# Delta rule: the four taps of a convolution issued in four schedule steps in place of two

## The chip, the cores and the metric

The kernel runs on one core of a Trainium2 chip. The metric is the device time of one execution in microseconds (us), as a median over runs. Engines are named as in the profile: PE is TensorE (matmuls), PEld its weight loads, DVE is VectorE, ACT is ScalarE, POOL is GpSimd, SP is SyncE, which issues the loads.

## The reference, cut to what matters

Two transformer blocks are computed for 512 tokens of width 1024 in float32. The change lies in the second block, in its gated delta rule with 8 heads of 128 keys and 128 values. Per head, the projections q, k, v (128 channels each) go through a causal convolution of four taps over time, channel by channel, and a SiLU:

```
qkv = silu(causal_dwconv(concat([qa, ka, va]), conv_w))     # conv_w: 4 taps per channel
out[:, t] = w0*x[:, t-3] + w1*x[:, t-2] + w2*x[:, t-1] + w3*x[:, t]
q = l2norm(q) * 128**-0.5 ;  k = l2norm(k)
# chunks of 64 tokens: a triangular system per chunk, then a scan over the 8 chunks
U = u - w @ S ;  o = qd @ S + p @ U ;  S = S * e + kd.T @ U
o = rmsnorm(o, head_norm) * silu(z)
```

The rest (attention branches, cross attention, two feed-forward parts, norms) is not touched.

## The kernel before, in words

**Products.** All large matrix products are made from weights in units of eight 128 x 128 blocks. A unit is loaded by SP into one of three `stage` buffers; ACT rounds it into `whi` (line 1449), and DVE or, in the delta-rule stage, POOL subtracts to get `wlo`. Each block is three matmuls of 128 x 512 (lines 1014, 1016, 1020: high by high, low input by high weight, high input by low weight). One schedule step `mm` holds two blocks, so six matmuls; a projection of a head is four `mm` steps and one `ev` step, in which DVE moves the sum from PSUM to SBUF. The `feed` of the unit after next is put into the order at the first `mm` step of each unit.

**The order.** A generator per job yields lists of steps; `mix` (line 297) takes one step from each generator in turn, `par` (line 316) puts step i of a job with n steps at place (i + 0.5) / n and merges the jobs by these places. `settle` (line 910) writes the resulting order down once, and every engine's program walks it in that order and waits on semaphores for what it needs. An engine never overtakes: an instruction that waits holds back all that stands behind it on its engine. A step that yields an empty list takes a place and issues nothing.

**A turn of the head loop** (`block2`, line 795). In turn h, `par` merges three jobs:
- `gdn_scan(h-1)` (line 775), 24 steps: three empty ones, then for each chunk n the step w(n) (from n = 1: PE multiplies the state, DVE subtracts into `cuu`) and s(n) (PE uses `cuu` for the state and the output, DVE updates the state `cs`), then the output's norm (oa_mm is the sum of squares on PE) and its gate.
- `gdn_prep(h)` (line 744), 13 steps: the triangular system, by P1, Y1, ... P5, Y5. P(n) is a product on PE that DVE masks into `gP`; Y(n) is two products on PE that DVE subtracts from X and Y (for n = 5 from Y alone). P(n+1) needs X of step n, Y(n) needs `gP` and the Y before. The key and value transpositions ride on the steps of P2 and P3. Its last step, `gp_uw`, multiplies Y by the values and the keys and needs the last Y. `gX`, `gY`, `gP`, `gL`, `gD`, `gRk` and `gRv` are all parts of the tile `ya`.
- `gdn_proj(h+1)` (line 691), 45 steps: by `mix`, 20 steps of the products k, q, v, z (k0 to k3 and an eviction, and so on) alternate with 25 steps of a chain: convolution of k, the sigmoids and SiLU products of v and z of the head before, convolution of q, sigmoids and SiLU of k and q, norm of k (square on ACT, sum k_mm on PE, root on ACT, product on DVE), convolution of v, norm of q. Each convolution waits with empty steps until its projection has been evicted.

Places in a full turn, from these counts: s2 0.312, w3 0.354, q3 0.367, s3 0.396, w5 0.521, v2 0.544, s5 0.562, w6 0.604, s6 0.646, z1 0.722, s7 0.729, Y4 0.731, z2 0.767, k_mm 0.789, P5 0.808, z3 0.811, k norm on DVE 0.833, first step of v's convolution 0.878, Y5 0.885, oa_mm 0.896, its second step 0.900, `gp_uw` 0.962.

Turn 0 has no scan; turns 1 to 6 have all three jobs; in turns 7 and 8 no convolution is left. The first head's `gdn_proj(0)` runs before the loop, mixed with the decay scalars.

**The convolution** is four DVE operations of 128 x 512: a TENSOR_SCALAR for the first tap (line 2080) and three SCALAR_TENSOR_TENSOR (called at line 2083, recorded at the helper's line 1820), each waiting for the one before. Before the change, the step with part 0 issues the first two and the step with part 1 the last two. DVE's additions and products of two tensors are recorded at line 1817, POOL's at line 2277, PE's small products at line 969 and transpositions at line 972.

Of the kernel before, what the change touches and what calls it, by code (L numbers as in the profile page):

```python
# [115 lines left out]
class Hand:  # L116
# [5 lines left out]
    def up(self, name, *keys, by=1):  # L122
        sem = SEM.get(name, name)
        n = self.k.count[sem] = self.k.count[sem] + by
        for key in keys:
            self.k.values[name, key] = n
        self.tail = name, n
        return self.k.sem(sem), by
# [9 lines left out]
class Kernel:  # L138
# [15 lines left out]
    def at(self, name, key):  # L154
        return self.sem(name), 1 if self.first else self.values[name, key]
# [132 lines left out]
def st(kind, what, *uses):  # L288
    return kind, what, uses
# [7 lines left out]
def mix(*parts):  # L297
    parts = list(parts)
    while parts:
        for p in list(parts):  # L300
            if (s := next(p, None)) is None:
                parts.remove(p)
            else:
                yield s
# [61 lines left out]
class Schedule:  # L366
# [324 lines left out]
    def gdn_proj(self, h):  # L691

        k, s = self.k, h % 2
        done = set()
        ce = [0]

        def silus(*items):
            us = []
            for e, (n, g, buf, ref) in enumerate(items):
                us.append(Use(f"ce{e}", [("silu", (n, g))]))  # L700
            yield [st("sig", (items, us), *us), st("tables", None)]
            for e, (n, g, buf, ref) in enumerate(items):
                yield [st("silu", (n, g, buf, e))]

        def later(g):
            return silus(("v", g, k.g3[g % 2]["v"], ("conv", ("v", g))), ("z", g, k.gz[g % 3], ("dve_ev", ("w_in_2", 3072 + 128 * g, 0))))
        if h == 8:
            yield [x for s_ in later(7) for x in s_]
            for _ in range(5):
                yield []  # L710
            return

        def products():
            for n in "kqv":
                j, x = "qkv".index(n), CX[n]
                yield from self.proj("w_in_2", 128 * (8 * j + h), k.cx[x][:, 3:3 + T], Use(f"cx{x}", [("conv", (n, h))]), "mix2")
                done.add(n)
            yield from self.proj("w_in_2", 3072 + 128 * h, k.gz[h % 3][:], Use(f"gz{h % 3}", [("gs_oz", h)]), "mix2")

        freed = {"q": [("pe_qk", h), ("gp_qd", h)], "k": [("pe_ktr", h)], "v": [("pe_vtr", h)]}  # L720

        def conv(n):
            while n not in done:
                yield []
            u = Use(f"g{n}{s}", freed[n])
            yield [st("conv", (n, h, 0, u), u)]
            yield [st("conv", (n, h, 1, None))]

        def unit(n, g):
            b = k.g3[s][n][:]  # L730
            return self.norm(("l2" + n, h), b, None, b, ("silu", (n, h)), k.cf("ones"), 1.0, g)

        def chain():
            yield from conv("k")
            if h:
                yield from later(h - 1)
            yield from conv("q")
            yield from silus(*((n, h, k.g3[s][n], ("conv", (n, h))) for n in "kq"))
            yield from unit("k", 1.0)
            yield from conv("v")  # L740
            yield from unit("q", 128 ** -0.5)
        yield from mix(products(), chain())
# [1057 lines left out]
def vector_program(k, dve):  # L1800
# [5 lines left out]
    def free(use):  # L1806
        for ref in use.before:
            if fresh(*ref):
                dve.wait_ge(*at(*ref))

    def wait(*refs):
        for ref in refs:
            if fresh(*ref):
                dve.wait_ge(*at(*ref))
# [4 lines left out]
    def stt(out, a, s, b, op0, op1):  # L1819
        return dve.scalar_tensor_tensor(out=out, in0=a, scalar=s, in1=b, op0=op0, op1=op1)  # L1820
# [252 lines left out]
    def conv(n, h, part, use):  # L2073
        j = "qkv".index(n)
        o, cx, c = k.g3[h % 2][n][:], k.cx[CX[n]], 8 * j + h
        w = [k.vec("conv_w_2", 24 * x + c) for x in range(4)]
        if part == 0:
            free(use)
            wait(("dve_ev", ("w_in_2", 128 * c, 0)))
            dve.tensor_scalar(o, cx[:, 0:T], w[0], None, ALU.mult).then_inc(*up("conv", (n, h, 0)))  # L2080
        for x in ((1,), (2, 3))[part]:
            dve.wait_ge(*at("conv", (n, h, x - 1)))
            stt(o, cx[:, x:x + T], w[x], o, ALU.mult, ALU.add).then_inc(*up("conv", (n, h, x), *([(n, h)] if x == 3 else [])))

# [90 lines left out]
    for kind, a in k.order:  # L2175
# [56 lines left out]
        elif kind == "conv":  # L2232
            conv(*a)
        elif kind == "gp_kk":
            prep_lt(*a)
        elif kind == "gp_xy":
            prep_xy(*a)
        elif kind == "gp_qd":
            prep_qd(*a)
        elif kind == "gp_rk":  # L2240
            prep_rk(*a)
        elif kind == "gp_rv":
            prep_rv(*a)
        elif kind == "gp_P":
            prep_P(*a)
        elif kind == "gp_Y":
            prep_Y(*a)
        elif kind == "gc_w":
            scan_u(*a)
        elif kind == "gc_s":  # L2250
            scan_s(*a)
        elif kind == "final":
            final()
        elif kind == "fence":
            for e in ("pe", "act", "pool"):
                if k.tails.get((a, e)):
                    name, n = k.tails[a, e]
                    dve.wait_ge(k.sem(name), n)
            k.tails[a, "dve"] = hand.tail
# [262 lines left out]
```

## Time and profile before

| | us |
|---|---|
| median of 3 runs (lowest to highest) | 2336.55 (2335.95 to 2339.43) |
| the profiled execution | 2336.14 |
| its span, first to last instruction | 2334.4 |
| PE / DVE / ACT / POOL busy | 2252.7 / 1155.1 / 892.9 / 427.7 |

The profiled execution took 1.74 us more than its span. Busy shares are averages over the whole span; for a part of the kernel the windows and the timeline are read. The matmuls are pipelined, so a row of PE can reach past the start of the next one; distances are best taken from start to start.

### The profile page before, as it was taken

Reading aid. Unit: us, or ns where it says so; the run is one execution under the profiler, and the core shown is the slowest. Engines: PE = TensorE matmul, PEld = TensorE weight load, DVE = VectorE, ACT = ScalarE, POOL = GpSimd, SP = SyncE. Lnnn points to the kernel's source line nnn. Section 1 sums busy time; section 2 is a strip of 40 time slices with the busy share of each in tenths; the row PEclk is TensorE's granted clock in tenths of the full one; section 3 lists DMA queues with packets and bytes.
Section 4 is the critical chain, followed back from the end, with each engine's and each line's share of the span. In section 5 each row is a group of like instructions: output and inputs, shape, how many; then the busy total and the mean of one; then the engine's idle time right before and its main releaser. Section 6 shows DMA issues by size and latency. Waiting matters only on the chain.

```text
span 2334.4 us, 32701 instructions
## 1 busy us (share of the span) xinstructions
PE 2252.7 (97%) x13058; PEld 1796.4 (77%) x13058; DVE 1155.1 (49%) x1956; ACT 892.9 (38%) x1428; POOL 427.7 (18%) x292
## 2 busy tenths in 40 slices
PE   7999999999999999999999999999999999999998
PEld 5766777888888888777777777777688988888886
DVE  6444554444544445565666522665445445435444
ACT  5444565223322223434444442444434434222223
POOL 1222221001201102444444332000011001101001
PEclk9999999999999999999999999999999999999999
DMA  5212212332333223311121113222132512333332
GB/s 183 76 42 90 65 55 74 98 99 92 98 97 102 92 98 94 99 63 46 46 81 39 46 64 126 73 73 91 55 99 91 163 37 91 99 100 93 99 98 82
DMA packets 58359, 198.96 MB, mean 85 GB/s; under 512 B 6736, under 2 KB 6864, under 8 KB 57952
## 3 DMA queue, kind: packets, MB, share of 16 engines
q1 hardware_dynamic: 58208, 196.86, 26.4%
q8 instruction: 105, 1.72, 0.3%
q14 instruction: 46, 0.38, 0.1%
HBM read 194.67 MB, written 2.16 MB: 84 GB/s over the span
## 4 chain that ended last, share of the span: by engine, by line
PE 88%; DVE 6%; ACT 3%; issue 2%; DMA 1%; POOL 0%; SPq 0%; DVEq 0%; ACTq 0%; POOLq 0%
PE bank L1014 24%; PE bank L1020 24%; PE bank L1016 24%; PE bank L969 13%; PE bank L972 2%; DMA stage<-in_wall 1%; ACT whi L1449 1%; DVE ya L1817 0%; DVE wlo L1817 0%; DVE gk L1820 0%; ACT bdpt L1605 0%; SPq L2368 0%; DVE sbA L1817 0%; DVE sbA L1982 0%; DVE nm1tmp L1820 0%
## 5 line engine op out<-in xcount | busy, mean ns | idle before, releaser
L1014 PE MATMUL bank<-hh,whi 128*128 128x512 f32 x1680 | 689.1, 410 | 8.5 <-ACT whi L1449 8.5
L1020 PE MATMUL bank<-hh,wlo 128*128 128x512 f32 x1680 | 658.7, 392 | 2.1 <-DVE wlo L1817 2.1
L1016 PE MATMUL bank<-hl,whi 128*128 128x512 f32 x1680 | 656.8, 391 | 0.0
L1817 DVE TENSOR_TENSOR wlo<-stage,whi 128x1024 fp32r<-128x1024 f32 x260 | 342.5, 1317 | 295.1 <-ACT whi L1449 294.6
L1449 ACT ACTIVATE whi<-stage 128x1024 fp32r<-128x1024 f32 x340 | 357.1, 1051 | 330.8 <-PE bank L1020 318.5
L1014 PEld LDWEIGHTS bank<-hh,whi 128*128 128x128 f32 x1680 | 317.1, 189 | 79.0 <-issue 8.4
L1020 PEld LDWEIGHTS bank<-hh,wlo 128*128 128x128 f32 x1680 | 316.3, 188 | 72.8 <-DVE wlo L1817 4.6
L1016 PEld LDWEIGHTS bank<-hl,whi 128*128 128x128 f32 x1680 | 317.4, 189 | 64.3 <-issue 5.1
L2277 POOL TENSOR_TENSOR wlo<-stage,whi 128x1024 fp32r<-128x1024 f32 x80 | 191.4, 2393 | 422.7 <-ACT whi L1449 422.7
L1817 DVE TENSOR_TENSOR x<-bank,x 128x512 f32<-128x512 f32 x80 | 55.3, 691 | 153.0 <-PE bank L1020 153.0
L2277 POOL TENSOR_TENSOR acc<-acc,sqb 128x512 f32<-128x512 f32 x41 | 54.4, 1326 | 317.1 <-ACT sqb L1462 316.5
L1016 PE MATMUL bank<-u1l,whi 128*128 128x512 f32 x256 | 99.6, 389 | 0.0
L1020 PE MATMUL bank<-u1h,wlo 128*128 128x512 f32 x256 | 99.6, 389 | 0.0
L1014 PE MATMUL bank<-u1h,whi 128*128 128x512 f32 x256 | 99.6, 389 | 0.0
L2277 POOL TENSOR_TENSOR u1l<-f1t,u1h 128x512 fp32r<-128x512 f32 x32 | 41.4, 1293 | 265.1 <-ACT u1h L1547 265.1
L2277 POOL TENSOR_TENSOR u2l<-f2s,u2h 128x512 fp32r<-128x512 f32 x22 | 28.4, 1292 | 299.7 <-ACT u2h L1556 299.7
L969 PEld LDWEIGHTS bank<-ya 64*64 64x64 f32 (+1 forms) x2048 | 58.6, 137 | 32.1 <-issue 16.4
L969 PE MATMUL bank<-ya 64*64 64x64 f32 (+2 forms) x2048 | 72.1, 231 | 5.9 <-DVE ya L1817 5.8
L1016 PE MATMUL bank<-u2l,whi 128*128 128x512 f32 x176 | 68.6, 390 | 0.0
L1547 ACT ACTIVATE u1h<-f1t 128x512 fp32r<-128x512 f32 x32 | 20.2, 631 | 126.6 <-DVE f1t L1817 126.6
L1020 PE MATMUL bank<-u2h,wlo 128*128 128x512 f32 x176 | 68.5, 389 | 0.0
L1014 PE MATMUL bank<-u2h,whi 128*128 128x512 f32 x176 | 68.5, 389 | 0.0
(367 smaller groups left out, 3437.9 us busy)
## 6 DMA issues: line engine op xcount, KB each, us to landing
stage<-in_wall SPq DMA_DIRECT2D x340, 512.0 KB, 3.5
band<-in_toep SPq DMA_DIRECT2D x16, 256.0 KB, 4.4
x<-in_xT SPq DMA_DIRECT2D x8, 256.0 KB, 5.4
fb<-rowsf SPq DMA_DIRECT2D x8, 256.0 KB, 3.8
gbc<-rows SPq DMA_DIRECT2D x8, 256.0 KB, 3.3
gbc<-rowsc SPq DMA_DIRECT2D x16, 128.0 KB, 3.7
out_y<-fout SPq DMA_DIRECT2D x8, 256.0 KB, 2.4
memx<-in_memT SPq DMA_DIRECT2D x1, 1024.0 KB, 8.7
```

What stands on the lines that cost most here:

```text
L969: return pe.matmul(out, w, r, start=start, stop=stop, skip_group_check=True)
L972: return pe.transpose(out, in_, k.cf("ident"))
L1014: pe.matmul(o, wh, hi, start=j == 0, stop=False)
L1016: pe.matmul(o, wh, lo, start=False, stop=False)
L1020: i = pe.matmul(o, wl, hi, start=False, stop=end)
L1449: act.activation(k.whi[u % NSPLIT][:], k.stage[u % NSTAGE][:], ACT.Copy).then_inc(*up("whi", u))
L1547: act.activation(k.u1[0][:, a["t"] % 16, :], a["b"][:], ACT.Copy).then_inc(*up("sp_hi", ("u1", a["t"])))
L1817: return dve.tensor_tensor(out, a, b, op)
L2277: return pool.tensor_tensor(out, a, b, op)
```

## The change

A convolution yields four steps, one for each tap, in place of two; the DVE program issues one operation in each of them. Order, operands and number of the operations are as before.

```diff
@@ gdn_proj, conv @@
             u = Use(f"g{n}{s}", freed[n])
             yield [st("conv", (n, h, 0, u), u)]
-            yield [st("conv", (n, h, 1, None))]
+            for x in range(1, 4):
+                yield [st("conv", (n, h, x, None))]
@@ vector_program, conv @@
             dve.tensor_scalar(o, cx[:, 0:T], w[0], None, ALU.mult).then_inc(*up("conv", (n, h, 0)))
-        for x in ((1,), (2, 3))[part]:
+        else:
+            x = part
             dve.wait_ge(*at("conv", (n, h, x - 1)))
             stt(o, cx[:, x:x + T], w[x], o, ALU.mult, ALU.add).then_inc(*up("conv", (n, h, x), *([(n, h)] if x == 3 else [])))
```

## Rows read from the trace of the kernel before

**Rows 1.** The page: busy time and share of each engine, then POOL's weight split.
```profile
PE 2252.7 (97%) x13058; PEld 1796.4 (77%) x13058; DVE 1155.1 (49%) x1956; ACT 892.9 (38%) x1428; POOL 427.7 (18%) x292
...
L2277 POOL TENSOR_TENSOR wlo<-stage,whi 128x1024 fp32r<-128x1024 f32 x80 | 191.4, 2393 | 422.7 <-ACT whi L1449 422.7
```

**Rows 2.** Windows: length, busy time (instructions) by engine, granted clock, DMA; one, five turns.
```profile
1111.53:1159.40 47.87, 45.49 (x488) 35.21 (x488) 30.80 (x59) 20.57 (x30) 20.55 (x14) 1.00 0.18 56
1063.66:1303.01 239.35, 227.41 (x2441) 176.07 (x2441) 154.04 (x291) 102.97 (x146) 102.69 (x70) 1.00 0.17 56
```

**Rows 3.** Waits of PE in one turn: us in total, times, longest.
```profile
PE bank L969 <- DVE cuu L1817: 1.4, 2, 1.1
PE bank L969 <- DVE ya L1817: 0.7, 1, 0.7
```

**Rows 4.** Timeline (start, us, engine, line, operation, count, idle before) around s2.
```profile
1127.37 1.47 POOL L2277 TENSOR_TENSOR gz<-gz,ce 128x512 f32<-128x512 f32 x1
...
1127.73 1.66 DVE L1820 SCALAR_TENSOR_TENSOR gk<-cx,vecs,gk 128x512 f32<-128x512 f32 x1
...
1129.97 0.27 DVE L1817 TENSOR_TENSOR cuu<-cu,bank 64x128 f32<-64x128 f32 x1
...
1130.39 0.46 PE L969 MATMUL bank<-cuu,ckd 128*128 128x128 f32 x2 [1.12 <-DVE cuu L1817]
```

**Rows 5.** Timeline, PE at s6 of the same turn.
```profile
1146.95 0.46 PE L969 MATMUL bank<-cuu,ckd 128*128 128x128 f32 x2 [0.29 <-DVE cuu L1817]
```

**Rows 6.** Timeline from Y4 (1151.70) to gp_uw (1159.40), then POOL's next operation.
```profile
1151.70 0.69 PE L969 MATMUL bank<-ya 64*64 64x64 f32 x32
...
1152.33 0.50 PE L1014 MATMUL bank<-hh,whi 128*128 128x512 f32 x1
1152.44 0.75 DVE L1817 TENSOR_TENSOR ya<-ya,bank 128x256 f32<-128x256 f32 x2 [2.12 <-PE bank L969]
...
1153.82 1.02 PE L969 MATMUL bank<-sqb,cft 128*128 128x512 f32 x2
...
1156.32 0.69 DVE L1820 SCALAR_TENSOR_TENSOR gk<-gk,sqb 128x512 f32<-128x512 f32 x1 [0.33 <-ACT sqb L1491]
...
1157.75 0.48 DVE L2080 TENSOR_SCALAR gv<-cx,vecs 128x512 f32<-128x512 f32 x1
...
1159.40 2.13 PE L969 MATMUL bank<-ya 64*64 64x128 f32 x32 [0.71 <-DVE ya L1817]
...
1161.60 1.28 POOL L2277 TENSOR_TENSOR ya<-ya,gz 128x512 f32<-128x512 f32 x1 [10.39 <-DVE ya L1820]
```

**Rows 7.** Timeline from P2 (1132.40) to s3 (1135.56).
```profile
1132.40 0.68 PE L969 MATMUL bank<-ya 64*64 64x64 f32 x16
...
1133.87 0.48 PE L1014 MATMUL bank<-hh,whi 128*128 128x512 f32 x1
...
1135.12 0.29 DVE L1817 TENSOR_TENSOR cuu<-cu,bank 64x128 f32<-64x128 f32 x1
...
1135.56 0.46 PE L969 MATMUL bank<-cuu,ckd 128*128 128x128 f32 x2
```

**Rows 8.** Timeline, PE: turn 0's Y4, gp_uw, next key product; a later turn's key product.
```profile
1006.81 0.70 PE L969 MATMUL bank<-ya 64*64 64x64 f32 x32
...
1014.44 2.18 PE L969 MATMUL bank<-ya 64*64 64x128 f32 x32 [1.68 <-DVE ya L1817]
...
1020.53 0.69 PE L969 MATMUL bank<-gk 128*64 128x64 f32 x16
...
1163.91 0.69 PE L969 MATMUL bank<-gk 128*64 128x64 f32 x16
```

**Rows 9.** Windows (columns as in rows 2) around three stretches in which PE idles.
```profile
1012.00:1020.00 8.00, 6.32 (x56) 4.46 (x56) 3.70 (x7) 2.74 (x7) 0.00 (x0) 0.79 0.00 0
1389.00:1397.00 8.00, 5.30 (x22) 3.77 (x21) 0.00 (x0) 2.44 (x3) 4.69 (x2) 1.00 0.25 73
1638.00:1649.00 11.00, 8.26 (x40) 3.78 (x38) 8.45 (x36) 5.48 (x18) 0.00 (x0) 0.69 0.01 1
```

## The prediction

> **What bounds the kernel now.** I read the page's busy shares first: PE is busy 97% of the span [rows 1]. Only the delta-rule stage of the second block is touched, so next come windows over that stage: five turns of its head loop take 239.35 us, 47.87 each, and in one turn PE is busy 45.49 us and DVE 30.80 [rows 2]. PE bounds a turn too, and what the change can win is PE's idle 2.38 us a turn. The waits of PE in that turn name it: 1.4 us in two waits for `cuu` and 0.7 us in one for `ya` [rows 3]. The timeline shows them. The scan's second state product starts 1.12 us late, because `cuu` (0.27 us) stood on DVE behind a convolution operation (gk, 1.66 us, lengthened while POOL multiplied gz for 1.47 us) and the prep's subtractions behind it [rows 4]. The same wait at chunk 6 is 0.29 us [rows 5]. At the end of the turn `gp_uw` starts 0.71 us late, since its last `ya` operand follows two operations on gv [rows 6].
>
> **What the change moves.** No instruction is added or removed: each convolution still has one TENSOR_SCALAR and three SCALAR_TENSOR_TENSOR on DVE. What changes is the list of steps. `gdn_proj` has 45 steps in a full turn: 20 of products and 25 of the chain, alternating, so the last product step is the 39th, at (38+0.5)/45 = 0.86 of the turn, and the last projection matmuls (z3) stand at 0.81. With three convolutions of four steps, the chain has 31 and the list 51: z3 falls to 36.5/51 = 0.72. `par` places `gdn_scan` (24 steps) and `gdn_prep` (13) as before, so against them every product step of PE is pulled forward and the end of the turn is left without any. With the matmul steps go the weight units: ACT's split, POOL's low half and SP's next load are issued at the first step of each product. These keep their cover: a unit is split a whole product ahead, a product now takes 10 of 51 steps, some 9.4 us, and the longer half of a split, POOL's, takes 2.39 us [rows 1]. I cost them at nothing; without that cover a product would wait up to those 2.39 us for its low weights. The sigmoids on ACT and their products on POOL move the other way, the value and gate pair from 0.344 to 0.382 of the turn, the key and query pair from 0.567 to 0.657, and on POOL the third split now comes ahead of the value product. Their users still come later (the value transposition at 0.50, the k square at 0.775 on ACT), so these cost nothing as well; if one were late, PE would stand at the transposition or at k_mm.
>
> Working the two lists through gives these places, with one projection step of six matmuls at 1152.33 to 1153.82 = 1.49 us [rows 6].
>
> 1. Turn's start to the state product s3. Products q0 to q3 each move one gap ahead: q0 before s1, q1 before the prep's Y1, q2 between w2 and s2, q3 before P2. So the convolution operation no longer delays s2: minus 1.12 [rows 4], and one product step more lies ahead of s2: plus 1.49. But nothing is left between w3 and s3. Before, PE ran q3 there from 1133.87, while DVE worked through the `gP` product, two products on the transposed keys and then `cuu` at 1135.12; s3 came at 1135.56, 3.16 after P2 at 1132.40 [rows 7]. That distance is DVE's and stays. So PE waits some 1.6 us at s3, in place of 1.12 at s2, and behind it in PE's queue stand v0, Y2 and w4, on which DVE waits next. Net at s3: **+0.37**.
> 2. s3 to Y4. Two product steps (z2, z3) come in from the tail: +2.98. s6 now has z1 in front of it: -0.29 [rows 5]. s5 loses its cover and stands right behind w5, as s6 did: +0.29. Sum **+2.98**.
> 3. Y4 to `gp_uw`. Before: 1151.70 to 1159.40, 7.70 us, with z2, k_mm, P5, z3, Y5 and oa_mm on PE [rows 6]. After, z2 and z3 are gone. P5 follows Y4 directly and must wait for DVE's X half: 0.74 to the start of the pair, about 0.38 for its first half, 0.15 to PE, together 1.27 after Y4's start. P5 takes 0.61 to the next start (I take it as Y4's step, 1151.70 to 1152.33, near enough). Then k_mm, which stood ahead of P5, and from there the chain is what it was: 2.50 us to the k norm on DVE (1153.82 to 1156.32), 0.65 for that norm, then gv's first two operations and the last Y: 1.65 (1157.75 to 1159.40) [rows 6]. This order stays, since one gv operation followed by another is the same work in two steps. Sum 1.27 + 0.61 + 2.50 + 0.65 + 1.65 = 6.68, so **-1.02**: of the 2.98 us taken out, only 1.02 shows. The rest is PE waiting, about 2.2 us ahead of `gp_uw`, where 0.71 was, with the q norm's sum and the next turn's first key product queued behind it.
>
> A full turn: 0.37 + 2.98 - 1.02 = **+2.33 us**. Turns 1 to 6 run all three lists: 14.0. Turn 0 has no scan: its tail was 7.63 us (1006.81 to 1014.44) [rows 8], now 6.68, with the two product steps ahead of it: +2.0. Turns 7 and 8 hold no convolution. In the first head's own pass, ahead of turn 0, k_mm falls behind z3; DVE's chain there is the same, so I take nothing, between -1 and +1. Sum **+16.0 us**.
>
> **The clock.** A longer wait has a second price. In turn 0 PE idled 1.68 us before `gp_uw`; from there to the next turn's first key product it took 1014.44 to 1020.53 = 6.09 us, against 1159.40 to 1163.91 = 4.51 behind a wait of 0.71 [rows 6, 8]. The difference of 1.58 us is the granted clock, which averaged 0.79 over the eight microseconds there, so part of the time on its lower level of 1.2 GHz [rows 9]. Of three stretches with long idles, two show such a fall (from 1012 and from 1638) and one does not (from 1389), although PE was busy only 5.30 of its 8 us [rows 9]. Nothing in the rows fixes it, so between none and all of the six full turns I take four: 4 x 1.58 = **+6.3**. Turn 0 pays it already.
>
> **Sum.** The profiled execution took 2336.14 us, 1.74 beyond its span and 0.41 under the median of 2336.55. 2336.55 + 16.0 + 6.3 = **2358.9 us**, 1.0% slower.
>
> **A rule weighed.** The gk row is 1.66 us long and ends after POOL's gz, while the gv operation that meets no POOL work takes 0.48 [rows 4, 6]; POOL stood idle 10.39 us over the whole tail [rows 6]. The Trainium skill, page "SBUF — State Buffer", section "SBUF: two separate sides", says that a VectorE operation with two SBUF inputs and a GpSimd operation exclude each other for the whole instruction. The row agrees. By it, single steps would not shorten a convolution that meets POOL, and whatever stands behind that one operation still waits; the third rival is this.
>
> **The rivals.**
> - *The clock stays up.* Same sum without the 6.3: 2352.6. For it: the idle at 1389 kept full clock. Against: turn 0's wait is at the very same instruction and is shorter than the one I expect.
> - *The tail gains and the middle holds: faster.* Place: DVE in the scan. If PE's products find the tail's chain finished, because pulling the key chain's operations apart lets `gk`'s square, norm and so Y5 come earlier, the waits of 1.12, 0.29 and 0.71 go and nothing replaces them: -2.1 x 6 = -12.7, and turn 0's 1.68 too: 2322. It decides at k_mm: if this product starts before Y4 rather than behind P5, the change wins. Against it: in the new list the k square is at 0.775 and k_mm at 0.814 of the turn, where P5 is at 0.808, so k_mm is later, not earlier.
> - *POOL holds a convolution step in front of `cuu`.* The first gq step now stands between the value product and `cuu` of chunk 5. If POOL's split or sigmoid products run then, it lasts as POOL does (1.47 [rows 4]) in place of 0.48: +1.0 at s5, six times: 2365. Against: those POOL operations depend on q3's end and should be through some 4 us before.
> - *Half of it is hidden.* If the 1.6 us at s3 and the tail overlap with drains and weight loads that I count twice, and the clock stays, little is left: +4 or less, 2340.
>
> **How the numbers follow.** Forecast (tail wait and some clock loss) 0.52; clock up 0.26; POOL 0.06; these are slower. Half hidden 0.09, the same. Faster 0.07. A measurement of this kernel tells about 0.2%, 4.7 us, from no change, so slower 0.84, same 0.09, faster 0.07. Low end: clock up, with the tail's two estimated terms (1.27, 0.65) and s3's net each 0.4 smaller per turn: 2352.6 - 7 = 2345. High end: all six turns lose clock (9.5) and half the POOL case: 2336.55 + 16 + 9.5 + 5 = 2367. Within the slower cases alone that is the range as well.
>
> **What the changed profile would show.** PE's wait for `cuu` of 1.12 at s2 gone, with gk's operations at 0.48 and 0.75 since POOL's gz comes later; a wait of about 1.5 at the `cuu` right behind the transposed keys; P5 about 0.65 behind Y4 for `ya`; `gp_uw` waiting some 2.1 for `ya`, with gv operations just before on DVE; turns of about 50.2 us (51.8 with the clock down); the granted clock under 1.00 behind some of these waits. DVE, ACT and POOL busy times per turn stay, except that DVE loses some blocked time. I am wrong if z3 still stands behind P5, if PE idles under 2.4 us a turn, or if a product waits for `wlo`.

## The result, and the profile after

The changed kernel takes 2366.52 us (median of 4 runs, 2365.9 to 2380.73) where the kernel before takes 2336.25 (4 runs beside it, 2335.36 to 2339.43): a ratio of 1.0141, 95% interval 1.0122 to 1.016. By this ratio, in which all four runs have their weight, the long one of 2380.73 too, it is 1.4% slower; the medians alone stand 1.3% apart. The forecast was 1.0% slower, 2358.9 us. Its high end of 2367 lies just above the median of 2366.52, and below 1.0141 x 2336.55 = 2369 and the longest run. The direction was right, the size too small.

The profiled execution took 2366.69 us with a span of 2364.9, 30.5 more than before. The page's busy line answers to [rows 1]:

```profile
span 2364.9 us, 32701 instructions
...
PE 2264.9 (96%) x13058; PEld 1806.2 (76%) x13058; DVE 1140.2 (48%) x1956; ACT 894.2 (38%) x1428; POOL 423.8 (18%) x292
```

The counts are the same. DVE is busy 14.9 us less (its convolutions meet POOL less often), yet the kernel is slower, and PE, with the very same matmuls, is busy 12.2 us longer. That points to the clock for part of the loss.

Windows of three turns, from one `gp_uw` to the next (columns as in [rows 2]):

```profile
1072.50:1123.89 51.39, 46.77 (x489) 36.20 (x489) 28.64 (x59) 20.70 (x30) 20.27 (x14) 0.97 0.15 52
1123.89:1176.81 52.92, 48.30 (x488) 37.26 (x488) 28.46 (x59) 20.79 (x30) 19.99 (x14) 0.94 0.15 51
1176.81:1226.61 49.80, 45.17 (x489) 35.24 (x489) 28.61 (x59) 20.70 (x30) 20.09 (x14) 1.00 0.16 54
```

Three lengths stand where one stood. The turn at clock 1.00 takes 49.80, so the schedule alone costs 49.80 - 47.87 = 1.93 us a turn. The other two lengths are 1.59 and 3.12 longer at a lower mean clock: within such a turn the granted clock drops from its level of 2.4 GHz to that of 1.2 GHz for 3.41 or 6.83 us by the trace. Such a stretch is called a fall below. What PE waits for in the second of these turns answers to [rows 3]:

```profile
PE bank L970 <- DVE ya L1818: 2.6, 2, 2.1
PE bank L970 <- DVE cuu L1818: 1.8, 2, 1.5
```

The timeline of a turn at full clock shows where the 1.5 is. Around s2 and s3, against [rows 4, 7]:

```profile
1194.63 0.27 DVE L1818 TENSOR_TENSOR cuu<-cu,bank 64x128 f32<-64x128 f32 x1
1194.83 0.74 DVE L1821 SCALAR_TENSOR_TENSOR gk<-cx,vecs,gk 128x512 f32<-128x512 f32 x1
...
1195.77 0.38 PE L970 MATMUL bank<-cuu,ckd 128*128 128x128 f32 x2
...
1197.70 0.68 PE L970 MATMUL bank<-ya 64*64 64x64 f32 x16
...
1200.42 0.29 DVE L1818 TENSOR_TENSOR cuu<-cu,bank 64x128 f32<-64x128 f32 x1
...
1200.86 0.46 PE L970 MATMUL bank<-cuu,ckd 128*128 128x128 f32 x2 [1.50 <-DVE cuu L1818]
```

`cuu` for s2 no longer stands behind a gk operation of 1.66 us, and s2 (1195.77) waits for nothing. But s3 (1200.86) waits 1.50: it comes 3.16 us behind P2 (1197.70), the same distance as in [rows 7], and the product step that filled it is gone. Then the end of the turn, against [rows 6]:

```profile
1219.91 0.69 PE L970 MATMUL bank<-ya 64*64 64x64 f32 x32
...
1221.13 0.68 PE L970 MATMUL bank<-ya 64*64 64x64 f32 x16 [0.53 <-DVE ya L1818]
...
1221.74 1.13 PE L970 MATMUL bank<-sqb,cft 128*128 128x512 f32 x2
...
1224.35 0.69 DVE L1821 SCALAR_TENSOR_TENSOR gk<-gk,sqb 128x512 f32<-128x512 f32 x1 [2.00 <-ACT sqb L1492]
1224.95 0.48 DVE L2081 TENSOR_SCALAR gv<-cx,vecs 128x512 f32<-128x512 f32 x1
1225.47 0.75 DVE L1821 SCALAR_TENSOR_TENSOR gv<-cx,vecs,gv 128x512 f32<-128x512 f32 x1
1226.14 0.42 DVE L1818 TENSOR_TENSOR ya<-ya,bank 128x256 f32<-128x256 f32 x1
...
1226.61 2.99 PE L970 MATMUL bank<-ya 64*64 64x128 f32 x32 [2.07 <-DVE ya L1818]
```

From Y4 (1219.91) to `gp_uw` (1226.61) it is 6.70 us, 7.70 before, with two product steps fewer. P5 waits 0.53, and `gp_uw` 2.07 where it waited 0.71. The chain ahead of it is the forecast's: k_mm, the root on ACT, the norm of k, two operations on gv, the last Y. What follows this wait is shown by two windows of PE alone (length, PE busy, clock, DMA share, GB/s), behind a `gp_uw` at 1176.81 and behind the one at 1226.61:

```profile
1176.00:1186.00 10.00, 9.19 (x102) 1.00 0.00 0
1226.00:1236.00 10.00, 9.39 (x61) 0.66 0.00 0
```

The same wait of 2.07 and the same order of work behind it, and once the clock stays at 2.4 GHz, once it averages 0.66, two thirds of the stretch on the level of 1.2 GHz: 61 matmuls are done in place of 102.

One more place lost time, ahead of turn 0. In the first head's own pass, from 946 us on, PE's rows of the kernel before show the sums of squares of k and q with a step of six projection matmuls between them (the first of the six is shown); the first line is a small product that opens the pass, the second POOL's SiLU product on the key:

```profile
946.51 1.06 PE L969 MATMUL bank<-cft,ya 16*128 16x16 f32 x8 [2.22 <-DVE ya L1820]
...
967.67 1.74 POOL L2277 TENSOR_TENSOR gk<-gk,ce 128x512 f32<-128x512 f32 x1
...
974.35 1.12 PE L969 MATMUL bank<-sqb,cft 128*128 128x512 f32 x2 [0.76 <-ACT sqb L1516]
974.91 0.79 PE L1014 MATMUL bank<-hh,whi 128*128 128x512 f32 x1
...
977.50 1.12 PE L969 MATMUL bank<-sqb,cft 128*128 128x512 f32 x2 [0.63 <-ACT sqb L1516]
...
979.94 0.69 PE L969 MATMUL bank<-gk 128*64 128x64 f32 x16
```

After, POOL, ACT and PE at the same place:

```profile
946.37 1.06 PE L970 MATMUL bank<-cft,ya 16*128 16x16 f32 x8 [2.22 <-DVE ya L1821]
...
972.79 2.38 POOL L2279 TENSOR_TENSOR wlo<-stage,whi 128x1024 fp32r<-128x1024 f32 x1 [5.24 <-ACT whi L1450]
975.13 1.26 POOL L2279 TENSOR_TENSOR gk<-gk,ce 128x512 f32<-128x512 f32 x1
976.42 0.63 ACT L1517 ACTIVATE sqb<-gk 128x512 f32<-128x512 f32 x1 [3.71 <-POOL gk L2279]
977.11 1.13 PE L970 MATMUL bank<-sqb,cft 128*128 128x512 f32 x2 [2.31 <-ACT sqb L1517]
980.25 2.08 PE L970 MATMUL bank<-sqb,cft 128*128 128x512 f32 x2 [2.02 <-ACT sqb L1517]
...
984.81 0.88 PE L970 MATMUL bank<-gk 128*64 128x64 f32 x16
```

POOL's weight split of z's first step now stands ahead of the key's SiLU product, which ran at 967.67 before and runs at 975.13 now. Nothing stands between the two sums any more. The waits are 2.31 and 2.02 in place of 0.76 and 0.63, and the second sum lasts 2.08 in place of 1.12, at the lower clock. From the pass's small product at 946.51 before, 946.37 after, to turn 0's first key product (979.94, 984.81) it is 38.44 us in place of 33.43: +5.0. Of these, 2.9 lie ahead of the key's sum (30.74 in place of 27.84 from the small product). The other 2.1 lie behind the sum of q, from which it is 4.56 to the key product in place of 2.44: there the clock stood at 1.2 GHz throughout (a window of PE alone, columns as above), in a fall of 6.83 us that the kernel before does not have.

```profile
978.40:985.20 6.80, 4.95 (x16) 0.50 0.00 0
```

### The profile page after: what moved, and what is told of

Its sections match the earlier page's. It is cut to its first block, busy times and chain, and to the rows that moved or that the text cites. A ratio compares the mean times of both kernels' runs of the same rounds, so it can differ in the third digit from the quotient of the medians.

```text
span 2364.9 us, 32701 instructions
## 1 busy us (share of the span) xinstructions
PE 2264.9 (96%) x13058; PEld 1806.2 (76%) x13058; DVE 1140.2 (48%) x1956; ACT 894.2 (38%) x1428; POOL 423.8 (18%) x292
## 4 chain that ended last, share of the span: by engine, by line
PE 88%; DVE 5%; ACT 3%; issue 2%; DMA 1%; POOL 1%; SPq 0%; DVEq 0%; ACTq 0%; POOLq 0%
PE bank L1015 24%; PE bank L1021 24%; PE bank L1017 24%; PE bank L970 14%; PE bank L973 2%; DMA stage<-in_wall 1%; ACT whi L1450 1%; DVE wlo L1818 0%; DVE ya L1818 0%; ACT sqb L1490 0%; ACT bdpt L1606 0%; DVE sbA L1818 0%; POOL wlo L2279 0%; SPq L2370 0%; DVE sbA L1983 0%
```

## The experiments

**Theory.** The loss comes from the places: a longer list of steps pulls PE's products away from the waits that they covered, each long wait can drop the clock, and POOL's queue in the first pass is reordered. The single taps do no harm. **Rivals:** the single taps themselves cost (a step held by POOL, more steps in DVE's way); the lower clock is not the wait's doing.

### The list without the taps

The taps stay in pairs, but the list is as long as after the change; PE, ACT and POOL have the same order as after.

```diff
-            yield [st("conv", (n, h, 1, None))]
+            yield []
+            yield [st("conv", (n, h, 1, None))]
+            yield []
```

> The kernel before, with its two DVE operations in each of two steps, and an empty step after each: the convolution has four steps, so PE, ACT and POOL have the changed kernel's order, DVE keeps the pairs. Theory A (the length of the list pulls the products forward and bares PE's waits at s3, P5 and gp_uw): as slow as the changed kernel, 2360 to 2375 us, with waits of about 1.5 at s3 and 2 at gp_uw. Theory B (the single operations on DVE cost the time): near the kernel before, 2336 to 2342 us.

Measured: 2378.24 us, ratio 1.0173 (1.0158 to 1.0188). PE's waits in one turn:

```profile
PE bank L971 <- DVE cuu L1819: 2.6, 3, 1.5
PE bank L971 <- DVE ya L1819: 2.6, 2, 2.1
```

The waits at s3, P5 and `gp_uw` are those of the changed kernel (1.50, 0.53, 2.07). At s5 and s6 they are 0.67 and 0.47 where the single taps left 0.30 and none: 0.84 a turn. The clock fell behind every `gp_uw` of turns 0 to 6 in this execution. So the list's length alone makes the whole loss, and the single taps take some of it back: 2378.24 - 2366.52 = 11.7 us.

### The taps without the list

Single taps at places between the old ones; every other step keeps its place, so PE, ACT and POOL have the order of the kernel before. The first head's pass keeps pairs.

```diff
+def apart(place, steps):
+    pairs = [i for i, s in enumerate(steps) if len(s) == 2 and all(x[0] == "conv" for x in s)]
+    made = [(place[i], n, s) for n, (i, s) in enumerate(enumerate(steps)) if i not in pairs]
+    for i, j in zip(pairs[::2], pairs[1::2]):
+        gap = (place[j] - place[i]) / 2
+        taps = [[x] for x in steps[i] + steps[j]]
+        made += [(place[i] + n * gap, 1000 + n, t) for n, t in enumerate(taps)]
+    made.sort(key=lambda m: m[:2])
+    return [m[0] for m in made], [m[2] for m in made]
...
-        i = min((i for i in range(len(parts)) if done[i] < len(parts[i])), key=lambda i: (done[i] + 0.5) / len(parts[i]))
+        i = min((i for i in range(len(parts)) if done[i] < len(parts[i])), key=lambda i: place[i][done[i]])
...
```

> Single operations in steps of their own, spaced evenly over the places of the old pairs; everything else, all steps of PE, ACT and POOL, stays at its place of before. In the head loop alone; the first head's pass keeps pairs. Theory A: the wait of 1.12 at s2 goes and the 0.71 at gp_uw shrinks to about 0.05, since the last Y is behind one operation on gv and not two; 1.8 us in each of six turns, 0.7 in turn 0, 1.6 if turn 0 keeps its clock: 2322 to 2328 us, faster. Theory B: slower than before by some 10 us or more.

Measured: 2322.51 us, ratio 0.9936 (0.9921 to 0.9951), faster than both. A turn, and PE's waits in it:

```profile
1104.40:1150.13 45.73, 45.17 (x489) 35.27 (x488) 29.18 (x59) 20.44 (x29) 20.57 (x14) 1.00 0.17 59
```

```profile
PE bank L984 <- DVE cuu L1832: 0.3, 1, 0.3
PE bank L984 <- DVE cs L2179: 0.2, 1, 0.2
```

PE's idle time falls from 2.38 us a turn to 0.56. The timeline shows how, first at s2, then at the end of the turn:

```profile
1120.25 1.47 POOL L2293 TENSOR_TENSOR gz<-gz,ce 128x512 f32<-128x512 f32 x1
...
1121.15 0.27 DVE L1832 TENSOR_TENSOR cuu<-cu,bank 64x128 f32<-64x128 f32 x1
...
1121.35 1.71 DVE L1835 SCALAR_TENSOR_TENSOR gk<-cx,vecs,gk 128x512 f32<-128x512 f32 x2
...
1121.98 0.38 PE L984 MATMUL bank<-cuu,ckd 128*128 128x128 f32 x2
...
1149.26 0.48 DVE L2095 TENSOR_SCALAR gv<-cx,vecs 128x512 f32<-128x512 f32 x1
...
1149.65 0.42 DVE L1832 TENSOR_TENSOR ya<-ya,bank 128x256 f32<-128x256 f32 x1
1149.98 1.54 DVE L1835 SCALAR_TENSOR_TENSOR gv<-cx,vecs,gv 128x512 f32<-128x512 f32 x2
```

POOL's gz lasts 1.47 as in [rows 4], but `cuu` now goes ahead of the gk operation that meets it, and that operation meets only its end: two gk operations take 1.71 together, where in [rows 4] a single one took 1.66. And the last `ya` has one gv operation ahead of it, not two. The rival that the taps themselves cost is out.

### The first head's pass alone

Four places only for the first head, two for the others.

```diff
+            yield [st("conv", (n, h, 0, u), u)] + ([st("conv", (n, h, 1, None))] if h else [])
+            if h:
+                yield [st("conv", (n, h, t, None)) for t in (2, 3)]
+                return
             for x in range(1, 4):
                 yield [st("conv", (n, h, x, None))]
```

> Four steps in the first head's pass ahead of the loop, two in the head loop. The changed kernel lost about 6.8 us up to turn 0's gp_uw, of which I had put 2.0 in turn 0 and none in this pass. Theory A': the pass itself costs some 4 to 5 us, because k_mm and the q norm's sum wait for ACT's squares (2.31 and 2.02 us in the changed kernel, 1.4 in all before) and the clock falls behind them: 2339 to 2342 us. Rival: the loss there belongs to turn 0, and this kernel stays at 2335 to 2338 us.

Measured: 2341.05 us, ratio 1.002 (1.001 to 1.003). The two sums waited 2.75 and 2.02 here, turns were back at 47.87. Against the kernel before on the same chip (2337.25) that is +3.8. To turn 0's first key product the pass itself lost 5.5 (38.89 in place of 33.43); this execution had no fall behind turn 0's `gp_uw`, which the kernel before has.

Then the same with POOL's split of that one unit given to DVE:

```diff
+            z = self.proj("w_in_2", 3072 + 128 * h, k.gz[h % 3][:], Use(f"gz{h % 3}", [("gs_oz", h)]), "mix2")
+            if h == 0:
+                yield [st("lo_engine", "dve")] + next(z) + [st("lo_engine", "pool")]
+            yield from z
```

> The kernel of e3_head0_only (four steps in the first head's pass alone), but the low half of the one weight unit that is fed at z's first step of that pass is subtracted by DVE, not by POOL. Theory A'' (in that pass the four steps put this split ahead of the key's SiLU product on POOL, and the split waits for ACT, which waits for the last tap of q; the key's norm comes late by that): POOL is free for the key's product right after its sigmoid, PE's waits for ACT's squares are back at 0.6 to 0.8 each and 2335 to 2339 us result. Rival (k_mm behind z3 on PE, or DVE's own order, costs the time): stays at 2340 to 2343 us.

Measured: 2338.69 us, ratio 1.001 (1.0001 to 1.002); 1.8 over the kernel before of this chip (2336.89). POOL's product on the key and PE's two sums:

```profile
968.58 1.74 POOL L2285 TENSOR_TENSOR gk<-gk,ce 128x512 f32<-128x512 f32 x1
...
975.70 1.02 PE L976 MATMUL bank<-sqb,cft 128*128 128x512 f32 x2
978.74 1.23 PE L976 MATMUL bank<-sqb,cft 128*128 128x512 f32 x2 [2.02 <-ACT sqb L1523]
```

The key's product is early again and the first wait is gone: about 3.9 of the pass's 5.5 us come back (35.03 to the first key product). The medians show less of it, 2.0; in the profiled execution a fall of the clock from 1642 us lasted 10.24 us, where it was 6.83 in the kernel without this edit. The second sum's wait of 2.02 stays, with nothing between the two sums, where the kernel before had six matmuls. Behind it the clock still fell, for 3.41 us in place of 6.83: from this sum to the key product it is 3.72 us, where the kernel before took 2.44 and the one without this edit 4.57. So 1.3 of the 1.6 us that are left are the lower clock, and 0.9 of the 3.9 that came back are the shorter fall. That the missing step is what bares this wait was not tried by itself.

### The wait behind the lower clock

The changed kernel, and in turns 0 to 6 eight matmuls of 128 x 512 ahead of the wait at `gp_uw`. Their results are overwritten by the product that follows.

```diff
+        free(u["ub"])
+        if h < 7:
+            for _ in range(8):
+                pe.matmul(bank[3], k.hh[:, 0, 0:128], k.hh[:, 0, :], start=True, stop=True, skip_group_check=True)
         pe.wait_ge(*at("gp_Y", (h, 5)))
         wait(("gp_rv", h))
-        free(u["ub"])
```

> The changed kernel with eight more 128 x 512 matmuls on PE in the wait ahead of gp_uw in turns 0 to 6 (about 1.85 us of a wait of 2.07; their result is overwritten by the product that follows). Theory C (PE's idle there is what makes the granted clock fall, 1.6 us or 3.1 us at a time): the falls behind gp_uw go, the waits stay as long in sum, turns all take 49.8 us: 2351 to 2358 us. Rival (the clock falls for the whole stretch of small products, or for another cause): falls stay, 2364 to 2372 us, or more if the added matmuls delay gp_uw.

Measured: 2355.52 us, ratio 1.0073 (1.0058 to 1.0088). PE does more work and the kernel is 11.0 us faster than the changed one. Two of its turns, and the end of the first:

```profile
1070.57:1120.38 49.81, 47.03 (x497) 36.71 (x497) 28.62 (x59) 20.70 (x30) 20.10 (x14) 1.00 0.18 54
1219.95:1271.26 51.31, 48.53 (x496) 37.73 (x496) 28.71 (x59) 20.68 (x30) 20.07 (x14) 0.97 0.19 63
```

```profile
1117.74 2.41 PE L1290 MATMUL bank<-hh 128*128 128x512 f32 x8
...
1120.38 0.87 PE L970 MATMUL bank<-ya 64*64 64x128 f32 x12 [0.23 <-DVE ya L1821]
```

The wait is 0.23, `gp_uw` comes no earlier (turns without a fall take 49.76 to 49.81, as the 49.80 at full clock), and the clock fell behind none of the `gp_uw`. It fell once in the loop, near 1244 for 3.41 us, in the stretch of s3, whose wait is still there; that is the turn of 51.31. So taking the idle time out of that wait takes the falls away, and the schedule without them costs 49.8 a turn.

### Giving back the cover, one wait at a time

The changed kernel with v's four taps moved behind Y5, so that the last `ya` has no gv operation ahead of it (the same place-moving merge as above):

```diff
...
+            if kind == "conv" and what[0] == "v":
+                at = 0.886 + 0.002 * what[2]
...
```

> The changed kernel with v's four single operations placed right behind the prep's last Y (places 0.886 to 0.892) in the turns; all other steps stay. Theory A (gp_uw waits for a chain on DVE: k's norm, two operations on gv, last Y): the wait at gp_uw falls by the two operations, from 2.07 to about 0.9, seven turns gain some 8 us and most of the clock falls behind it go too: 2346 to 2356 us. Rival (gp_uw waits for PE's and ACT's part alone, or the operations merely move the delay to the next turn): within 4 us of the changed kernel.

Measured: 2349.86 us, ratio 1.0054 (1.004 to 1.0067). `gp_uw` waits 0.89 in place of 2.07, and turns at full clock take 48.6, 1.2 less. In the profiled execution the clock fell behind none of the `gp_uw` of turns 1 to 6; it fell behind turn 0's, which waited 1.94, for 6.83 us, and once near 1243 for 3.41, again in the stretch of s3. So the falls go with the shorter wait too, with no matmul added.

The changed kernel with the first step of v's product moved ahead of s3 in turns 1 to 6:

```diff
...
+            if kind == "mm" and what[0].col // 1024 == 2 and what[1] == 0:
+                at = 0.390
...
```

> The changed kernel with one product step, v0, moved from behind s3 to in front of it (place 0.390) in turns 1 to 6; all else stays. Theory A (the wait at s3 is bared only because no product step lies between w3 and s3): it falls from 1.50 to about 0.1, turns without a clock fall take 48.4 us in place of 49.8: some 8 us less, 2355 to 2360 us. Rival (PE waits the same time a step later, at w4 or s4): no change beyond 3 us.

Measured: 2359.36 us, ratio 1.0094 (1.0073 to 1.0115), with executions from 2351.4 to 2365.48. A turn of the profiled one (2365.48), and its waits:

```profile
1126.77:1178.28 51.51, 48.34 (x489) 37.18 (x489) 28.44 (x59) 20.81 (x30) 20.03 (x14) 0.93 0.16 52
```

```profile
PE bank L987 <- DVE ya L1835: 4.7, 3, 2.1
PE bank L987 <- DVE cuu L1835: 0.3, 1, 0.3
```

The first line counts the 2.07 at the window's left edge as well as that at its right; without it 2.6 in two waits are left, as in the changed kernel. The wait at s3 is gone, yet the turn is longer than the 49.80: the clock fell for 6.83 us behind every `gp_uw` of turns 1 to 5, and for 10.24 behind turn 0's. The kernel's runs follow their mean clock (2365.48 at 0.983, 2351.4 at 0.989). The next one has both, this edit and the eight matmuls.

> The kernel of e7_cover_s3 (v0 in front of s3) with the eight added matmuls of e4_fill_wait in the wait ahead of gp_uw. e7 took 51.4 to 51.6 us a turn with the clock fallen behind every gp_uw. Theory C (PE's waits make the clock fall, and a fall of 6.8 us costs 3.1): without falls turns take 48.4 us, six times 3.1 less than e7's profiled execution, and runs agree within some 3 us where e7's spread over 14: 2344 to 2349 us. Rival (e7's turns are slow for a reason other than the clock): about 50 us a turn or more, 2354 us or more.

Measured: 2347.56 us, ratio 1.0044 (1.0027 to 1.006), executions within 3.8 us. Turns take 48.32 to 48.37 with no fall: 49.80 - 48.35 = 1.45, so the lost step at s3 costs what s3 waited.

### A version that beats both

The taps without the list, and two product steps moved to the two waits that were left (w1, s6): k's last before w1, v's last before s6.

```diff
...
+            if kind == "mm" and what[1] == 6 and what[0].col // 1024 == 2:
+                at = 0.625
+            if kind == "mm" and what[1] == 6 and what[0].col // 1024 == 1:
+                at = 0.160
...
```

> e2_taps_alone with two product steps of the turns moved: k3 from in front of s0 to behind it, v3 from in front of w6 to between w6 and s6. By theory A the last two waits of PE in a full turn (0.21 at w1, 0.29 at s6) find cover: 0.5 us or a little more in six turns, 3 us: 2317 to 2321 us. Rival (the steps that lose their neighbour, w6 behind s5 above all, wait in turn): 2322 us or more.

Measured: 2319.45 us, ratio 0.9925 (0.9911 to 0.9938). Its waits in one turn:

```profile
PE bank L1001 <- DVE cs L1852: 0.5, 1, 0.5
```

Two waits of 0.3 and 0.2 are gone, and one of 0.5 for the state has come up at w2, where no step was taken away. Ahead of that state update on DVE stands a copy into `ceg` that begins earlier than in the kernel with the taps alone but takes 1.99 us where it took 1.19; in both traces it ends within 0.03 us of POOL's weight split beside it. Turns take 45.45, 0.28 less than 45.73. The two ratios' intervals overlap, the times do not (2319.14 to 2321.05 against 2321.71 to 2323.87), though these come from different chips; the turns of the traces say that this one is ahead.

## Why the prediction was right or wrong

**What held.** PE bounds the turn, and the list's length decides. **Step 1**: s2's wait is gone and s3 waits 1.50 (1.6 taken), 3.16 behind P2. But the stretch from the turn's start to s3 takes 24.05 us where it took 24.03, so its net is +0.02 and not the forecast's +0.37. **Step 2**: s6's wait is gone and s5's is 0.30 (0.29 taken); s3 to Y4 is +2.91 (2.98 taken). **Step 3**: P5 waits 0.53 (0.65 taken), `gp_uw` 2.07 (2.2 taken), and Y4 to `gp_uw` is 6.70 (6.68 taken). The turn is +1.93, not +2.33: 0.4 a turn less, nearly all of it from step 1; why that step costs nothing, the trace does not say. Turn 0, from its first key product to `gp_uw`, went from 34.50 to 36.30: +1.8, 2.0 taken. The cover of the weight splits held in the loop: no product waited for `wlo`.

**What failed, first: "In the first head's own pass, ahead of turn 0, k_mm falls behind z3; DVE's chain there is the same, so I take nothing, between -1 and +1."** It cost 5.0. The step looked at DVE's chain and not at POOL's queue, though I had noted that on POOL a split comes ahead of the SiLU product and set it aside with **"Their users still come later (...), so these cost nothing as well"**. In a full turn that is so. In the first pass, where no scan and no prep run beside the chain, it is not: the split waits 5.24 for ACT, whose half of it stands behind the sigmoid of q, the key's product stands behind the split, the square behind that, and PE behind the square. It also missed that the two sums lose the product step between them, which k_mm's move behind z3 says outright, and that the clock's term belonged here too: 2.1 of the 5.0 are the fall behind the sum of q.

**Second, the clock's term: "Nothing in the rows fixes it, so between none and all of the six full turns I take four: 4 x 1.58".** Four falls it was in the profiled execution, behind turns 1, 2, 4 and 6; that the number came out is luck, since nothing in the rows gave it. The price was wrong: it came from a single fall of 3.41 us [rows 8, 9]. Three of the four lasted 6.83 us and cost 3.1 to 3.3 each. The trace of before has such a long fall too, in the stretch from 1638 at clock 0.69 [rows 9]; that row was listed and not priced.

**The sum, corrected.** Turns 6 x 1.93 = 11.6 (14.0 taken), turn 0 1.8 (2.0), first pass 5.0 (0), clock 1.59 + 2 x 3.12 + 3.3 = 11.1 (6.3; the 3.3 is turn 7's 45.64 against 42.32, which lies behind turn 6's `gp_uw`), together 29.5 of the 30.5 measured. In the rest, about 1, one more fall stands, at 1422 us, behind the head loop.

**The range.** Its high end priced all six falls at 1.58, 9.5 together; at 3.12 they are 18.7. With that and the first pass's 5.0 the end would have stood at 2367 + 9.2 + 5 = 2381, and the slowest run took 2380.73. That the two meet is partly luck: this sum still holds 2.4 too much for the turns and 5 for a rival that did not come.

**The rivals.** "The clock stays up" was the wrong case for this kernel, but its size was tested: with the wait filled the kernel takes 2355.5, where that rival said 2352.6 without the first pass's 5.0. "POOL holds a convolution step" did not come: `cuu` of chunk 5 stood behind a gq operation of 0.48. Two later gq operations were held, to 1.29 and 1.58 in place of 0.75, while POOL ran, and no wait of PE stands behind them. That agrees with the Trainium skill, page "SBUF — State Buffer", section "SBUF: two separate sides", as weighed before; only, the 0.48 set against gk's 1.66 there is a TENSOR_SCALAR, and the like operation takes 0.75. "The tail gains" was decided where the prediction put it, at k_mm: it stands behind P5 and the tail loses. What the prediction lacked was the case that the two halves of the change pull against each other: the single taps by themselves, at places between the old ones, gain 14.7 us (2337.25 - 2322.51), and the longer list by itself, with the pairs kept, costs 41.0 (2378.24 - 2337.25).

## What to carry to other kernels

Where jobs are merged by their fraction done, adding a step to one job moves all its other steps: split an operation by giving the pieces places between the old ones, and the rest stays where it covers waits. When a list is reordered, follow every in-order queue, in the short first pass as well as in the steady turn. A new wait of two microseconds on PE is not priced by its length alone: look in the trace for the longest clock fall behind such a wait, and put that price at the far end of the range.

## What was not expected of the hardware

Behind one and the same wait of 2.07 us at the same instruction the granted clock stayed up (behind two of the six `gp_uw` of turns 1 to 6), fell for 3.41 us (one) or for 6.83 us (three), at 1.59 or about 3.1 to 3.3 us a time. Nor does the length of the wait order them: behind turn 0's `gp_uw` the clock fell for 3.41 us after a wait of 1.68 (before) and of 3.13 (after), stayed up after 1.68 (four steps in the first pass alone), and fell for 10.24 after 3.13 (s3 covered). Which one comes was not settled; it differs from turn to turn and from one execution to the next: the changed kernel's runs reach from 2365.9 at a mean clock of 0.987 to 2380.73 at 0.980. Eight matmuls whose results nobody uses, put into the wait, made the kernel 11.0 us faster, and the two kernels that have them spread over 3.5 and 3.8 us from run to run. Their counterparts without them, the changed kernel and the one with s3 covered, spread over 15 and 14. The kernel with the long list and paired taps, in whose profiled execution the clock fell behind every `gp_uw` of turns 0 to 6, spread over 3.8 only, around its long 2378.24.
